# Attention passes in another order, and a second norm whose transposes are made by DMA

## The diff under test

The order of the passes becomes dilation 4, 1, 16. In the pass of dilation 16 the units, and with them the tiles that are normalised into `at`, go in the order 0, 2, 4, 6, 1, 3, 5, 7; the first copies of the next pair wait for the first four of these tiles, and those of the third residue class of dilation 4 for all eight. The second norm multiplies by reciprocal deviation and gain in one VectorE operation, with the gain broadcast over the partitions by a load, and a transposing DMA from SyncE's queue writes `uT`. TensorE's transposes and VectorE's copies out of PSUM go. A few buffers are moved to make room.

```diff
-            seq = [(p, g) for p in range(4) for g in (0, 1, 2)]
+            seq = [(p, g) for p in range(4) for g in (1, 0, 2)]
+            TORD = (0, 2, 4, 6, 1, 3, 5, 7)
...
             def unit(num):
                 n, j = num // NU, num % NU
-                per = GROUPS[seq[n][1]][1] // 256
+                g = seq[n][1]
+                per = GROUPS[g][1] // 256
+                if g == 2:
+                    return n, 2 * TORD[j // 2] + j % 2, 0
                 return n, j // per, j % per
...
-                        for tt in range(8):
-                            tsl = slice(tt * 512, (tt + 1) * 512)
-                            e.wait_ge(a_rq, 8 * p + tt + 1)
+                        for q in range(8):
+                            tsl = slice(TORD[q] * 512, (TORD[q] + 1) * 512)
+                            e.wait_ge(a_rq, 8 * p + q + 1)
...
                     e.wait_ge(t_pv, num + 1)
-                    if num % NU == 0 and n >= 1:
-                        if n % 3 == 0:
+                    if num % NU == 0 and n % 3:
+                        e.wait_ge(v_os, tiles_before[n])
+                    if n >= 1 and n % 3 == 0 and u == 0:
+
+                        if c == 0:
+                            e.wait_ge(p_at, 16 * p - 8)
+                        elif c == 2:
                             e.wait_ge(p_at, 16 * p)
-                        else:
-                            e.wait_ge(v_os, tiles_before[n])
...
+                e.dma_start(out=g2[:], in_=dap(g2_d.tensor, 0, [[0, 128], [1, D]])).then_inc(d_g2, 16)
+
+                def to_channels(i):
+
+                    e.wait_ge(v_xs3, i + 1)
+                    e.dma_start_transpose(out=uT[:, :, i * 128:(i + 1) * 128], in_=xs[i % 2][:]).then_inc(d_t3[i % 2], 16)
+
...
                     e.dma_start(out=token_rows(h_scr, i, D), in_=hT[i % 2][:]).then_inc(d_h[i % 2], 16)
-
-            def tr3(e, i):
-                e.wait_ge(v_xs3, i + 1)
-                if i < 2:
-
-                    e.wait_ge(v_os, tiles_before[-1])
-                else:
-                    e.wait_ge(v_back3, i - 1)
-                transposes(e, xs[i % 2], TB_[i % 2]).then_inc(t_tr3, 1)
+                    to_channels(i)
...
-                        e.wait_ge(p_at, 48 + 2 * (tt + 1))
+                        e.wait_ge(p_at, 48 + 2 * (TORD.index(tt) + 1))
...
                     if i >= 2:
-                        e.wait_ge(t_tr3, i - 1)
+                        e.wait_ge(d_t3[j], 16 * (i // 2))
                     e.wait_ge(v_h, i + 1)
-                    e.tensor_scalar(out=xs[j][:], in0=hT[j][:], scalar1=rstd[j][:], scalar2=None,
-                                    op0=ALU.mult).then_inc(v_xs3, 1)
-
-                def back(i):
-                    e.wait_ge(t_tr3, i + 1)
-                    norm_back(e, i, V_G2, TB_[i % 2]).then_inc(v_back3, 1)
+                    e.scalar_tensor_tensor(out=xs[j][:], in0=hT[j][:], scalar=rstd[j][:], in1=g2[:],
+                                           op0=ALU.mult, op1=ALU.mult).then_inc(v_xs3, 1)
...
                     if i == 0:
-                        e.wait_ge(v_back3, max(4 * (tt + 1), (0, 0, 31, 32)[n % RING] if n < RING else 0))
+                        e.wait_ge(d_t3[0], 32 * (tt + 1))
+                        e.wait_ge(d_t3[1], 32 * (tt + 1))
...
-                    if n == 0:
-
-                        tr3(e, 31)
```

More of the change, by code:

```diff
@@ L63, in build @@
     gF_d = din("gF", [1, D]).ap()
+    g2_d = din("g2", [1, D]).ap()
     out_d = nc.dram_tensor("out", [S_LEN, D], F32, kind="ExternalOutput").ap()
@@ L428, in s1_pool @@
                         load_taps(c + NWT)
-                e.dma_start(out=wqk0[:, 0], in_=w_q_d[0]).then_inc(d_wq[0], 16)
-                e.dma_start(out=wqk0[:, 1], in_=w_k_d[0]).then_inc(d_wk[0], 16)
+                e.dma_start(out=wqk0[:, 0], in_=w_q_d[4]).then_inc(d_wq[0], 16)
+                e.dma_start(out=wqk0[:, 1], in_=w_k_d[4]).then_inc(d_wk[0], 16)
                 for h in range(2):
@@ L919, in tile_no @@
             def tile_no(n, c, u):
-                return tiles_before[n] + c * tiles_a_class[seq[n][1]] + u
+                g = seq[n][1]
+                if g == 2:
+                    return tiles_before[n] + 2 * TORD.index(c // 2) + c % 2
+                return tiles_before[n] + c * tiles_a_class[g] + u
             def tiles_done(num):
@@ L937, in build @@
             for p in range(4):
-                for tt in range(8):
-                    norm_after.setdefault(8 * (3 * p + 2) + tt + 2, []).append((p, tt))
+                for q in range(8):
+                    norm_after.setdefault(8 * (3 * p + 2) + q + 2, []).append((p, q))
             def s3_pool(e):
@@ L1117, in decay, with norm_piece @@
                     e.activation(out=Ef[:], in_=DW[:, g * 256:(g + 1) * 256], func=AF.Exp, scale=-slope * GROUPS[g][0]).then_inc(a_ef, 1)
[L1119 to L1122, removed]
+                def norm_piece(p, q):
+                    tsl = slice(TORD[q] * 512, (TORD[q] + 1) * 512)
+                    m = 8 * p + q
+                    e.wait_ge(v_os, evicted_by(NU * (3 * p + 2) + 2 * q + 1))
                     if m >= 1:
@@ L1246, in build @@
             mg = [at_kb("mg%d" % i, 77.5 + 8 * i, [128, 8, 512], BF16) for i in range(2)]
-            gb = [at_kb("gb%d" % i, 24 + 2 * i, [128, 512], F32) for i in range(2)]
-            tm = [at_kb("tm%d" % i, 28 + 2 * i, [128, 512], F32) for i in range(2)]
+            gb = [at_kb("gb%d" % i, 34 + 2 * i, [128, 512], F32) for i in range(2)]
+            tm = [at_kb("tm%d" % i, 24 + 6 * i, [128, 512], F32) for i in range(2)]
             xt = [at_kb("xt3%d" % i, 56.5 + 4 * i, [128, D], F32) for i in range(2)]
@@ L1251, in build @@
             junk = at_kb("junk3", 32, [128, D], BF16)
-            xs = [at_kb("xs3%d" % i, 34 + 2 * i, [128, D], BF16) for i in range(2)]
+            xs = [at_kb("xs3%d" % i, 26 + 2 * i, [128, D], BF16) for i in range(2)]
             ssq = [at_kb("ssq3%d" % i, 38 + 0.125 * i, [128, 1], F32) for i in range(2)]
@@ L1261, in build @@
             d_h = [sem("h_stored%d" % i) for i in range(2)]
-            t_gb, t_ao, t_h, t_tr3 = sem("gateB_ready"), sem("attn_out_ready"), sem("h_ready"), sem("r2_transposed")
+            t_gb, t_ao, t_h = sem("gateB_ready"), sem("attn_out_ready"), sem("h_ready")
+            g2 = at_kb("g2b", 72.5, [128, D], F32)
+            d_g2 = sem("g2_landed")
+            d_t3 = [sem("r2_uT_landed%d" % i) for i in range(2)]
             a_gb, a_sq3 = sem("gateB_done"), sem("r2_square_done")
-            v_tm, v_h, v_xs3, v_back3 = sem("gated_done"), sem("h_done"), sem("r2_xs_done"), sem("r2_uT_done")
+            v_tm, v_h, v_xs3 = sem("gated_done"), sem("h_done"), sem("r2_xs_done")
             p_mg, p_std3, p_rstd3 = sem("merged_done"), sem("r2_var_done"), sem("r2_rstd_done")
             AO_, GB_, H_ = (0, 1), (2, 3), 4
-            TB_ = (6, 7)
             def order3(gate_piece, out_piece, back_piece):
@@ L1331, in s4_sp @@
                 load_a(1)
+                e.wait_ge(v_p, NG)
+                e.dma_start(out=g2[:], in_=dap(g2_d.tensor, 0, [[0, 128], [1, D]])).then_inc(d_g2, 16)
+                def to_channels(i):
+                    e.wait_ge(v_xs3, i + 1)
+                    e.dma_start_transpose(out=uT[:, :, i * 128:(i + 1) * 128], in_=xs[i % 2][:]).then_inc(d_t3[i % 2], 16)
                 for i in range(32):
@@ L1393, in out_piece @@
                     ins.then_inc(t_h, 1)
[L1395 to L1399, removed]
+                order3(gate_piece, out_piece, lambda i: None)
             def s4_dve(e):
@@ L1419, in out_piece @@
                     e.wait_ge(p_rstd3, i + 1)
+                    if i == 0:
+                        e.wait_ge(d_g2, 16)
                     if i >= 2:
-                        e.wait_ge(t_tr3, i - 1)
+                        e.wait_ge(d_t3[j], 16 * (i // 2))
                     e.wait_ge(v_h, i + 1)
-                    e.tensor_scalar(out=xs[j][:], in0=hT[j][:], scalar1=rstd[j][:], scalar2=None,
-                                    op0=ALU.mult).then_inc(v_xs3, 1)
-                def back(i):
-                    e.wait_ge(t_tr3, i + 1)
-                    norm_back(e, i, V_G2, TB_[i % 2]).then_inc(v_back3, 1)
[L1430 to L1436, removed]
+                    e.scalar_tensor_tensor(out=xs[j][:], in0=hT[j][:], scalar=rstd[j][:], in1=g2[:],
+                                           op0=ALU.mult, op1=ALU.mult).then_inc(v_xs3, 1)
+                order3(gate_piece, out_piece, lambda i: None)
             def s4_act(e):
@@ L1593, in s5_act @@
                     i, tt = n // 8, n % 8
+                    if n == 1:
+                        e.wait_ge(v_xs3, 32)
                     e.wait_ge(t_ua, n + 1)
@@ L1921, in _prep_weights @@
         "vecs": vecs,
+        "g2": np.ascontiguousarray(np.asarray(inp["norm_ffn_g"], f).reshape(1, D)),
         "gF": np.ascontiguousarray(np.asarray(inp["norm_final_g"], f).reshape(1, D)),
```

## The computation

```python
u = rms_norm(h, norm_mix_g)
conv_a, conv_gate, q, k, v, gate_logits = split(u @ w_in)
conv_out = silu(layer_norm(depthwise_conv(conv_a * sigmoid(conv_gate)))) @ w_conv_out
for g, (window, dilation) in enumerate(((128, 1), (512, 4), (2048, 16))):
    # 8 heads each; token t attends to t + j*dilation, |j*dilation| <= window/2
    o, lse = dilated_window_attention(q[g], k[g], v[g], window, dilation, slopes[g])
# per head slot: the three outputs, weighted by softmax over their lse, are summed
attn_out = sum_g(softmax_g(lse) * o) @ w_attn_out
gates = sigmoid(gate_logits + b_gate)
h = h + (gates[0] * conv_out + gates[1] * attn_out) @ w_out
un = rms_norm(h, norm_ffn_g)
a, val = split(depthwise_conv(un @ w_up))          # 2 x 2816 channels, width 3
h = h + (silu(a) * val) @ w_down
return rms_norm(h, norm_final_g)
```

## Baseline

| | |
|---|---|
| time, median of 3 runs | 2489.72 us (2489.57 to 2490.81) |
| time of the profiled execution | 2491.82 us |
| span of the profiled core (slowest of 8) | 2490.3 us |
| spans of the 8 cores | 2483.1 to 2490.3 us |
| busy: TensorE, VectorE, ScalarE, GpSimd | 95%, 57%, 43%, 30% |
| mean granted TensorE clock of the profiled core | 0.984 |

### Its profile

One profiled execution on the slowest core, in us unless ns is written; L12 is line 12 of the kernel. 1 busy time (PEld: TensorE's weight loads), 2 busy tenths in 40 slices (PEclk: granted clock), 3 DMA queues, 4 the chain that ended last, 5 costly groups with the idle time before them and its releaser, 6 DMA issues.

```text
span 2490.3 us, 39672 instructions; the slowest of 8 cores (2483.1 to 2490.3 us)
## 1 busy us (share of the span) xinstructions
PE 2370.3 (95%) x12369; PEld 1143.3 (46%) x12614; DVE 1422.4 (57%) x2180; ACT 1082.5 (43%) x1711; POOL 742.0 (30%) x783
## 2 busy tenths in 40 slices
PE   5999999899999989898899998999999999999998
PEld 3544555444445545454444444444444444444443
DVE  4543665644425766666734445788778887732222
ACT  2213444555534555556632222555555555511111
POOL 4432555233320121212243332344343443300000
PEclk9999999999999999999899999999999999999999
DMA  8644773522122222221456544123322122355552
GB/s 196 197 111 105 143 151 108 145 68 68 54 52 45 40 51 44 46 49 43 87 153 179 157 137 135 35 74 87 78 69 60 53 73 55 86 185 162 191 188 101
DMA packets 181226, 252.84 MB, mean 102 GB/s; under 512 B 57184, under 2 KB 137952, under 8 KB 176928
## 3 DMA queue, kind: packets, MB, share of 16 engines
q1 hardware_dynamic: 161680, 208.09, 27.4%
q0 software_dynamic: 19344, 42.21, 10.8%
HBM read 196.79 MB, written 95.42 MB: 117 GB/s over the span
## 4 chain that ended last, share of the span: by engine, by line
PE 60%; issue 3%; ACT 3%; DVE 2%; POOL 1%; ACTq 0%; DVEq 0%; POOLq 0%
PE ps L37 55%; PE ps L1067 3%; PE ps L1050 1%; ACT cv L1609 1%; DVE cv L1617 1%; POOL at L979 1%; DVE ca L1617 1%; POOL ab L1533 1%; PE ps L127 1%; ACT ca L1597 0%; ACT rl L1126 0%; PE ps L1045 0%; ACT pT L1144 0%; ACT rq L1131 0%; DVE t_uT L132 0%
## 5 line engine op out<-in xcount | busy, mean ns | idle before, releaser
L37 PE MATMUL ps<-t_uT,wuv 128*128 128x512 bf16 x1380 | 330.6, 379 | 5.0 <-issue 0.8
L37 PE MATMUL ps<-t_uT,wua 128*128 128x512 bf16 x1380 | 331.0, 380 | 2.2 <-DVE hT L1417 0.7
L1533 POOL TENSOR_TENSOR ab<-sa,cv 128x512 bf16<-128x512 f32 x154 | 195.8, 1272 | 371.2 <-DVE cv L1617 305.2
L37 PE MATMUL ps<-wd,actt 128*128 128x512 bf16 x1254 | 286.5, 380 | 4.8 <-DVE ca L1617 3.3
L1617 DVE SCALAR_TENSOR_TENSOR cv<-ps,t_vecs,cv 128x512 f32<-128x512 f32 (+1 forms) x352 | 218.4, 662 | 125.7 <-ACT cv L1609 125.7
L37 PEld LDWEIGHTS ps<-t_uT,wuv 128*128 128x128 bf16 x1408 | 134.3, 98 | 181.8 <-issue 31.7
L1617 DVE SCALAR_TENSOR_TENSOR ca<-ps,t_vecs,ca 128x512 f32<-128x512 f32 (+1 forms) x352 | 217.2, 659 | 0.3 <-ACT ca L1597 0.3
L37 PEld LDWEIGHTS ps<-t_uT,wua 128*128 128x128 bf16 x1408 | 137.8, 98 | 166.9 <-issue 1.6
L1572 ACT ACTIVATE sa<-ca 128x512 f32<-128x512 f32 x154 | 97.1, 630 | 267.7 <-DVE ca L1617 128.0
L37 PEld LDWEIGHTS ps<-wd,actt 128*128 128x128 bf16 x1280 | 125.6, 98 | 155.7 <-issue 6.0
L1222 DVE TENSOR_TENSOR pT<-pT,E 128x1024 bf16<-128x1024 bf16 (+1 forms) x192 | 137.0, 713 | 87.8 <-ACT pT L1144 87.8
(11 more groups left out here) (160 smaller groups left out, 3681.1 us busy)
## 6 DMA issues: line engine op xcount, KB each, us to landing
act_scr<-ab SPq DMA_DIRECT2D x20, 1024.0 KB, 3.9
t_xt<-x SPq DMA_DIRECT2D x32, 512.0 KB, 6.5
xt<-x SPq DMA_DIRECT2D x32, 512.0 KB, 4.6
h_scr<-hT SPq DMA_DIRECT2D x32, 512.0 KB, 5.3
ht<-h_scr SPq DMA_DIRECT2D x32, 512.0 KB, 3.8
out<-ot SPq DMA_DIRECT2D x32, 512.0 KB, 2.6
v_scr<-t_vt SPq DMA_DIRECT2D x96, 128.0 KB
vb<-v_scr SPq DMA_DIRECT2D x12, 1024.0 KB, 6.9
```

Of the source, the lines that this page charges most:

```text
L37: ins = e.matmul(out, lhsT=l, rhs=m, start=(i == 0), stop=(i == n - 1))
L1533: e.tensor_tensor(out=ab[b][:, tt * 512:(tt + 1) * 512], in0=sa[k % NSA][:], in1=buf(n, cv, c0v)[:], op=ALU.mult).then_inc(p_ab, 1)
```

## Expected

The prediction took TensorE to set the pace in both places the change acts, and summed 23 - 3 + 20 - 1 = 39 us of gain to 2450 us, 8 times in 10 between 2438 and 2477 us.

## Measured

Run time went down by 1.4%.

| | before | after |
|---|---|---|
| time, median | 2490.26 us | 2454.46 us |
| ratio, with its 95% interval | | 0.9857 (0.9839 to 0.9874) |
| span of core 2 | 2490.3 us | 2446.6 us |
| busy TensorE, VectorE, whole page (slowest core) | 2370.3, 1422.4 us | 2366.0, 1403.2 us |

The change makes the kernel 35.8 us faster, and the interval of the ratio lies wholly under 1. In some executions, of most of the kernels here, the cores of one die showed a lower granted clock and took 40 to 450 us longer; the ratios and comparisons leave these out, and a median that counts one of them, as both in this table do, is moved by it by 0.6 us at most (without them the two are 2489.72 and 2454.12 us, 35.6 us apart).

What follows compares the result with a forecast made beforehand.

Steps and rivals of the forecast that it cites:

- The borders: Attention, three borders between head pairs: TensorE's 18 us of waits and the slow matmuls behind them go, together about 23 us.
- discount: Attention borders: perhaps 3 us less gain than the 23 us, since ScalarE is nearly as full there.
- The slow matmuls: Attention, behind each border wait: eight matmuls slowed by the fallen clock; 3 x 1.7 us expected to go.
- the order of the passes moves nothing else: Attention: dilation 1 and 4 cost VectorE the same by copy or by add, so the order itself changes nothing else.
- The transposes: Second norm, behind the attention: 256 TensorE transposes lie on the path; removing them gains 20 of 25.5 us.
- 1 us of loss: Last four tiles before the up-projection: transposing DMAs follow closer without gate work between them, costing 1 us.
- The transposing DMAs stay hidden: Second norm, 32 DMAs of 256 KB: up to 9 us each stays hidden, as a buffer is free for two tiles.
- this rival: Second norm: a transposing DMA takes 11 us or more, holds up its queue, adds 2 us per tile; slower given 0.09.
- The sum: Whole kernel: attention and norm-stage gains less their losses, 23 - 3 + 20 - 1 = 39 us, so 2450 us.

## Afterwards

### Why the prediction was right, and where a step of it was not

**The main cause.** The kernel became 35.8 us faster, and about 23 us of that is one wait. At each of the three borders between head pairs, VectorE's first copy waited for GpSimd's last normalised tile, and TensorE for the copy: 18.1 us in three waits, and each time the matmuls behind it ran at the lower clock. With the change the first copies need four of the eight tiles only, and these waits sum to 2.4 us. When only this wait was set back from four tiles to all eight, with the new order kept, the kernel took 2477.87 us, 23.4 us more than the 2454.46 us of the change, and the 18.1 us stood in the trace again; about 2 us of the 23.4 lie between the two rounds of measuring, and the attention by itself became 22.2 us longer. The rest, 13.7 us in the stage of the second norm, is for 11.7 us TensorE's own time in the transposes: with them put back, their results unread, and nothing else, the kernel took 2467.28 to 2468.43 us, and these 11.7 us were back. The other 2.0 us lie in the last tiles, where VectorE sets the pace.

**The borders** were forecast at 23 us less a discount of 3 us, because ScalarE is nearly full there. Right as to the mechanism: the waits go (15.7 of the 18.1 us did; 0.8 us at each border stayed), and the clock comes back (eight matmuls in 1.90 us where they took 3.60 us). The slow matmuls were forecast at 1.7 us per border and cost 2.2 us, as the short matmuls around the eight ran slowly too (eight of them in 1.03 us for 0.61 us). The discount was needless: the attention became shorter by 24.4 us on the core compared, 21 to 25 us over the cores.

**That the order of the passes moves nothing else** was right. With the new order and the old wait the attention lasted 517.3 us on core 2 and 516.1 to 519.4 us over the cores, where the kernel before took 516.7 to 519.5 us.

**The transposes** were forecast at 20 of the 25.5 us that their rows show (19.5 us busy, 6.0 us waiting for VectorE's copies), on the ground that TensorE sets the pace of the whole stage and VectorE is not the limit. With 1 us of loss in the last tiles the forecast for the stage was 19 us; it became 13.7 us shorter, and with this part of the change alone the kernel took 2478.48 us, where in the same rounds the kernel before took 2492.14 us. This step was mis-sized, for two reasons. The busy time of a group of eight, 0.61 us, overlaps its neighbours: in the kernel before a group starts at 1539.42 us and the matmuls behind it at 1539.86 us, so TensorE loses 0.44 us per tile, 14 us over the 32, where 19.5 us stood in the row. And the 6.0 us of waits for VectorE's copy all lay between 1528 and 1556 us, in the last four tiles before the up-projection; TensorE's waits there (total, times, longest), and then its timeline:

```profile
PE ps L127 <- DVE t_uT L132: 6.0, 4, 1.9
PE ps L37 <- DVE hT L1417: 2.0, 2, 1.2
```

```profile
1539.42 0.61 PE L127 MATMUL ps<-t_ident,xs 128*128 128x128 bf16 x8 [1.89 <-DVE t_uT L132]
1539.86 3.62 PE L37 MATMUL ps<-wo,mg 128*128 128x512 bf16 x16
1545.08 0.61 PE L127 MATMUL ps<-t_ident,xs 128*128 128x128 bf16 x8 [1.60 <-DVE t_uT L132]
...
1550.75 0.61 PE L127 MATMUL ps<-t_ident,xs 128*128 128x128 bf16 x8 [1.61 <-DVE t_uT L132]
1552.09 2.84 PE L37 MATMUL ps<-t_uT,wua 128*128 128x512 bf16 x8 [0.73 <-DVE hT L1417]
```

(Both of the kernel before.) There TensorE isn't the limit, VectorE is. With no gate work between them the tiles follow each other by VectorE's order: residual add, square, deviation, scaling, then the next add. Before, that was 5.67 us per tile (the adds start at 1539.18 and 1544.85 us), and 1.22 us of it was the copy; after, it is 5.07 us, as the copy went and the scaling became dearer (1.28 us for 0.75 us). The 6.0 us were not gained: TensorE's waits in the last tiles summed to 8.0 us before and to 8.5 us after (1250 to 1556 us), 6.84 us of them in one wait for the last residual add, in place of 0.73 us:

```profile
PE ps L37 <- DVE hT L1429: 8.5, 2, 6.8
```

So the 1 us of loss forecast for the last four tiles was about 5 us too small. Putting the next add ahead of the scaling there brought the kernel to 2449.86 us, from 2454.0 and 2454.43 us without it, which shows whose order it was; those two were measured with the transposing DMAs of the last tiles issued later, which changed nothing.

**The transposing DMAs stay hidden.** Up to 9 us each was forecast to be harmless, and 11 us or more as the way to a slower kernel. They land in 3.2 us (median of core 2; the slowest in 11.1 us), and nobody waits for them: TensorE's only named waits from 1250 to 1556 us are the 8.5 us for residual adds, and each of VectorE's 32 scalings, which need the buffer free, waited for the deviation. So this rival never came near. Its price was also added up wrongly: 2 us on each of 32 tiles are 64 us, and less the 39 us of gain that ends at 2515 us; with 3 us it would be 2547 us, not 2510 us. The DMAs aren't free, though; their price stands in the section on the hardware.

**The sum** hit better than its terms. 23 - 3 + 20 - 1 = 39 us were forecast and 35.8 us measured, inside the range; but where 20 us stood for the attention about 23 us came, and where 19 us stood for the norm stage 13.7 us. The needless discount and the overrated transposes partly cancelled. That part is luck, and the closeness of the sum confirms neither term.

### What to carry to other kernels

Where a first write waits for a last read of the same buffer, look for an order of both in which the first write needs only the early part, and then shrink the wait: here one constant was worth 23 us. The busy time of short TensorE groups overstates what their removal gives (19.5 us against 14 us here); take the distance from the start of such a group to the start of the next. Before counting a wait as gained, ask in which tiles it lies and what chain sets the pace there: work taken off one engine in a stretch that another engine's order limits returns as a wait of a new name.

### What the runs showed of the hardware

A pause of TensorE can cost more than its length. A pause of 6.05 us in the attention was followed by eight matmuls in 3.50 to 3.60 us, against 1.90 us, at a granted clock of 0.50 (897.2 to 900.8 us): the lower of its two levels, 1.2 instead of 2.4 GHz. With a pause of 0.81 us in the same place the eight took 1.90 us at 1.00. How the same waiting is cut up matters too. Ahead of the up-projection, after the one wait of 6.84 us, the first eight matmuls took 3.57 us at 0.50 (1509.6 to 1513.1 us), and after 3.67 us they took 3.57 us as well. In the kernel before, behind 0.73 us and five waits of 0.92 to 1.89 us with work between them, they took 2.84 us at 0.64. With the transposes kept on TensorE and unread the tail is as long as with the change (27.7 against 27.5 us), its six waits are 0.39 to 1.51 us each, and the eight took 1.89 us at 1.00:

```profile
1526.65 1.89 PE L37 MATMUL ps<-t_uT,wua 128*128 128x512 bf16 x8 [0.94 <-DVE hT L1439]
```

The transposing DMAs move their bytes at about half the rate of the others. The last one of the kernel after ran with nothing beside it on core 2. These are the packets and the queue from 1512.9 to 1518 us, and then those from 1510.7 to 1512.5 us, the end of a plain store of `hT`:

```profile
DMA packets 1056, 0.26 MB, mean 51 GB/s; under 512 B 1056, under 2 KB 1056, under 8 KB 1056
...
q1 hardware_dynamic: 1056, 0.26, 26.8%
```

```profile
DMA packets 120, 0.43 MB, mean 237 GB/s; under 512 B 16, under 2 KB 16, under 8 KB 120
...
q1 hardware_dynamic: 120, 0.43, 58.6%
```

The transposing one kept all 16 engines busy for 0.268 x 5.1 = 1.4 us, about 190 GB/s, the store 0.586 x 1.8 = 1.06 us, about 410 GB/s. The same comes out of the whole stage, where transfers run beside each other. This is the list of DMA queues on core 2 from 1265 to 1481 us, after:

```profile
DMA packets 41396, 41.25 MB, mean 191 GB/s; under 512 B 27424, under 2 KB 34464, under 8 KB 41379
...
q1 hardware_dynamic: 40803, 40.00, 70.6%
...
t_uT<-xs SPq DMA_TRANSPOSE x25, 3.3
```

and before:

```profile
DMA packets 15650, 33.05 MB, mean 153 GB/s; under 512 B 967, under 2 KB 9491, under 8 KB 15635
...
q1 hardware_dynamic: 15059, 31.80, 48.3%
```

Before, the queue moved 31.80 MB in 0.483 x 216 = 104 us of all 16 engines, 305 GB/s. After, it moved 40.00 MB in 152 us. Of this, 25 transposes are 6.55 MB; if the other 33.45 MB went at the old 305 GB/s, they took 110 us, which leaves about 42 us for the 25, 1.7 us each and about 155 GB/s. This is an estimate, as it takes the other transfers' rate as unchanged. The Trainium skill, "Advanced Engine Details and Errata", section "X-Bar Transpose (TRN2)", says that transposing DMAs are as fast as regular ones on this chip and expects 350 to 400 GB/s. This case differs, and the measurement decides: at this size and shape (128 by 1024 in bf16, SBUF to SBUF, packets under 512 B) the DMA engines moved about 190 GB/s with such a DMA alone, and it cost about twice its bytes. The share of the DMA engines in the stage rose from 0.52 to 0.74, and the median landing of the loads and stores beside them didn't grow (4.2 and 5.2 us after, 4.6 and 5.5 us before). Whether a stage that already fills its queues would take them as quietly was not tried.
